# Scaling the exponentials by their inverse sum on ScalarE ahead of the transposes, in the first attention layer of block 2

### What does this kernel compute?

```python
def global_attention(q, k, v, k_ctx, v_ctx):   # told in short: keys of the tokens and of the context side by side
    s = einsum(q, concat(k, k_ctx)) * HEAD_DIM ** -0.5
    p = softmax(s)                              # exp(s - max) / sum
    return einsum(p, concat(v, v_ctx))
...
        x = x + gate[:, None] * jnp.matmul(y, w_out[layer])
        if need_ctx:
            x_ctx = x_ctx + c_gate * jnp.matmul(y_ctx, w_out[layer])
```

### What was edited?

In the first layer of block 2 the spreading products, the copy to `spread` and the multiplication at the evacuation go away. VectorE inverts the sums of pair i in iteration i (one iteration earlier in its program), ScalarE then multiplies the two rows of exponentials in place by the inverse, behind `take_features` of the same iteration, and TensorE's transposes wait for that product. VectorE's evacuation of the outputs becomes a plain copy. The second layer stays as it was.

```diff
         def second(u):
-            pe.wait_ge(*probs_at(2 + l, u))
+            pe.wait_ge(*(probs_at(3, u) if l else (probs_scaled, u + 1)))
...
         def values(i):
-            pe.wait_ge(*pair_inverted.at(2 + l, i))
+            if l:
+                pe.wait_ge(*pair_inverted.at(3, i))
...
-            for side in range(2):
+            for side in range(2 if l else 0):
                 inverse = stat[:, (u + side) % 4, 3, 1:2].to_broadcast([P, DH])
                 ins = mm(o[side * DH:(side + 1) * DH, P:2 * P], inverse, ident[:, :], start=True, stop=True)
...
     # ScalarE
-        if i >= 2:
+        if l and i >= 2:
             spread_sums(i - 2)
...
         for key in ended_in[(2 + l, i)]:
             take_features(l, key)
+        if l == 0 and i < PAIRS:
+            act.wait_ge(*pair_inverted.at(2, i))
+            for u in (2 * i, 2 * i + 1):
+                row = S4[:, u % 4, 0:SEQ if U[u][2] >= TILES else N4]
+                A_(row, row, ACT.Copy, scale=stat[:, u % 4, 3, 1:2]).then_inc(probs_scaled, 1)
...
     # VectorE
+        if l == 0:
+            dve.wait_ge(*filled("o", 2, i))
+            run(V.tensor_copy(dst, o[:, 0:P]), emptied("o", 2, i))
+            return
...
-            if 1 <= i <= PAIRS:
+            if l and 1 <= i <= PAIRS:
                 invert_sums(i - 1)
...
             if i < PAIRS:
                 splits.due("s", 2 + l, 2 * i + 1)
+                if l == 0:
+                    invert_sums(i)
                 finish_gates(i)
```

More of the change, by code:

```diff
@@ L458, in two_blocks @@
         pair_inverted = Signal(sem("pair_inverted"), soft_pairs + [(l, i) for l in (2, 3) for i in range(len(units_of_block2(l - 2)) // 2)])
-        sum_spread = Signal(sem("sum_spread"), soft_pairs + [(l, i) for l in (2, 3) for i in range(len(units_of_block2(l - 2)) // 2)])
+        sum_spread = Signal(sem("sum_spread"), soft_pairs + [(3, i) for i in range(len(units_of_block2(1)) // 2)])
+        probs_scaled = sem("probs_scaled")
         stick_summed = Signal(sem("stick_summed"), sticks)
@@ L1140, in values @@
                                 v = nv[:, b, h * DH:(h + 1) * DH]
-                            mm(o[side * DH:(side + 1) * DH, 0:P], v, PT2[:, side, n * P:(n + 1) * P], start=n == 0, stop=n == len(blocks) - 1)
-                    for side in range(2):
+                            ins = mm(o[side * DH:(side + 1) * DH, 0:P], v, PT2[:, side, n * P:(n + 1) * P],
+                                     start=n == 0, stop=n == len(blocks) - 1)
+                    for side in range(2 if l else 0):
                         inverse = stat[:, (u + side) % 4, 3, 1:2].to_broadcast([P, DH])
@@ L1735, in attention2 @@
                         take_high(A_(oT3r[:, 0], o3T, ACT.Copy), "o3")
-                spread_sums(PAIRS - 1)
+                if l:
+                    spread_sums(PAIRS - 1)
             act.wait_ge(*gained_sum.at(5))
@@ L2428, in take_values @@
                     dst = {"G": o2T, "W": o3T, "N": y3T}[kind][:, h // 2, t * P:(t + 1) * P]
-                    dve.wait_ge(*sum_spread.at(2 + l, i))
-                    run(V.tensor_tensor(dst, o[:, 0:P], spread[:, :], ALU.mult), emptied("o", 2 + l, i))
+                    if l == 0:
+                        dve.wait_ge(*filled("o", 2, i))
+                        run(V.tensor_copy(dst, o[:, 0:P]), emptied("o", 2, i))
+                        return
+                    dve.wait_ge(*sum_spread.at(3, i))
+                    run(V.tensor_tensor(dst, o[:, 0:P], spread[:, :], ALU.mult), emptied("o", 3, i))
                 def finish_gates(i):
```

### What does the profiler show before the change?

One profiled execution on the slowest core, in us unless ns is written; L12 is line 12 of the kernel. 1 busy time (PEld: TensorE's weight loads), 2 busy tenths in 40 slices (PEclk: granted clock), 3 DMA queues, 4 the chain that ended last, 5 costly groups with the idle time before them and its releaser, 6 DMA issues.

```text
span 1415.3 us, 21087 instructions
## 1 busy us (share of the span) xinstructions
PE 1393.4 (98%) x8200; PEld 1133.2 (80%) x8200; DVE 878.1 (62%) x1589; ACT 754.9 (53%) x1252; POOL 126.2 (9%) x138
## 2 busy tenths in 40 slices
PE   7999999999999999999999999999999999999998
PEld 6887777799988788777789988877777757888886
DVE  4555667666544455556866666568654477768665
ACT  5545786455434454578545555344546532453883
POOL 3042000000000000000000000000213242011220
PEclk9999999999999999999999999999999999999999
DMA  9675336697655675433679756435324201174210
GB/s 316 237 162 145 123 120 248 198 259 218 198 189 179 217 248 170 138 111 115 222 219 284 200 180 201 160 115 150 89 50 115 82 30 46 47 229 119 91 31 30
DMA packets 184338, 222.24 MB, mean 157 GB/s; under 512 B 6939, under 2 KB 103765, under 8 KB 184240
## 3 DMA queue, kind: packets, MB, share of 16 engines
q1 hardware_dynamic: 179376, 211.65, 47.6%
q0 software_dynamic: 3824, 9.24, 3.1%
q10 hardware_dynamic: 1040, 0.00, 0.0%
HBM read 217.85 MB, written 3.03 MB: 156 GB/s over the span
## 4 chain that ended last, share of the span: by engine, by line
PE 93%; DVE 4%; DMA 1%; ACT 1%; POOL 1%; issue 1%; SPq 0%; DVEq 0%; ACTq 0%
PE bank L635 25%; PE bank L637 25%; PE bank L636 25%; PE bank L1141 2%; PE bank L1117 2%; PE bank L1104 2%; PE bank L722 1%; PE bank L652 1%; DMA raw<-in_w_up 1%; DVE w_low L1889 1%; PE bank L786 1%; PE bank L872 1%; PE bank L908 1%; PE bank L665 1%; PE bank L1281 1%
## 5 line engine op out<-in xcount | busy, mean ns | idle before, releaser
L1889 DVE TENSOR_TENSOR w_low<-raw,w_high 128x1024 fp32r<-128x1024 f32 x344 | 413.0, 1212 | 283.7 <-ACT w_high L1423 279.2
L1423 ACT ACTIVATE w_high<-raw 128x1024 fp32r<-128x1024 f32 x352 | 365.3, 1047 | 321.4 <-PE bank L637 249.0
L635 PE MATMUL bank<-w_high,acts_r 128*128 128x512 f32 (+1 forms) x848 | 339.0, 400 | 3.3 <-DVE w_low L1889 2.4
L637 PE MATMUL bank<-w_high,acts_r 128*128 128x512 f32 (+1 forms) x848 | 330.0, 389 | 0.0
L636 PE MATMUL bank<-w_low,acts_r 128*128 128x512 f32 (+1 forms) x848 | 329.9, 389 | 0.0
L635 PE MATMUL bank<-acts_r,w_high 128*128 128x256 f32 (+1 forms) x736 | 228.1, 310 | 1.7 <-DVE arena L2361 1.3
L637 PE MATMUL bank<-acts_r,w_low 128*128 128x256 f32 (+1 forms) x736 | 224.1, 304 | 0.0
L636 PE MATMUL bank<-acts_r,w_high 128*128 128x256 f32 (+1 forms) x736 | 223.8, 304 | 0.0
L635 PEld LDWEIGHTS bank<-w_high,acts_r 128*128 128x128 f32 x848 | 159.8, 188 | 48.1 <-issue 9.4
L637 PEld LDWEIGHTS bank<-w_high,acts_r 128*128 128x128 f32 x848 | 159.7, 188 | 36.7
L636 PEld LDWEIGHTS bank<-w_low,acts_r 128*128 128x128 f32 x848 | 159.9, 189 | 32.6 <-issue 0.2
(11 more groups left out here) (322 smaller groups left out, 1610.5 us busy)
## 6 DMA issues: line engine op xcount, KB each, us to landing
raw<-in_w_in SPq DMA_DIRECT2D x69, 1024.0 KB, 5.2
raw<-in_w_up SPq DMA_DIRECT2D x64, 512.0 KB, 6.9
raw<-in_w_down SPq DMA_DIRECT2D x32, 1024.0 KB, 5.0
raw<-in_w_ada SPq DMA_DIRECT2D x24, 1024.0 KB, 7.8
raw<-in_w_in SPq DMA_DIRECT2D x34, 512.0 KB, 5.2
raw<-in_w_o SPq DMA_DIRECT2D x8, 1024.0 KB, 7.8
raw<-in_w_out SPq DMA_DIRECT2D x8, 1024.0 KB, 5.1
raw<-in_w_out_c SPq DMA_DIRECT2D x4, 768.0 KB, 5.1
```

The costliest lines, as they stand in the source:

```text
L635: mm(o, lh, rh, start=start, stop=False)
L637: return mm(o, ll, rh, start=False, stop=stop)
L1423: run(A_(high, src, ACT.Copy), (high_ready, n + 1))
L1889: run(V.tensor_tensor(low, src, high.bitcast(F32), ALU.subtract), split_done(n))
```

### How fast was the old version?

| | |
|---|---|
| time, median of 3 runs | 1416.58 us (1414.93 to 1416.75) |
| the profiled execution's own time | 1417.11 us |
| its span | 1415.3 us |
| TensorE matmul busy | 1393.4 us, 98% |
| VectorE busy | 878.1 us, 62% |
| ScalarE busy | 754.9 us, 53% |
| GpSimd busy | 126.2 us, 9% |
| chain that ended last, by engine | PE 93%, DVE 4%, DMA 1%, ACT 1%, POOL 1%, issue 1% |
| mean granted TensorE clock | 0.998 |

### Faster or slower?

Run time went up by 0.82%.

The changed kernel takes 1428.39 us (median of 4 runs, 1426.52 to 1429.88) against 1416.46 us before (4 runs beside it): ratio 1.0082, 95% interval 1.0069 to 1.0095. It is slower by 11.9 us. The profiled execution's span is 1428.0 us.

The account below looks back on a forecast made before the run. TensorE was taken as the bound, busy for all 20.00 us of 1080 to 1100 us. Terms: -4.0 + 6.6 + 2.0 + 1.4 + 1.2 + 0.8 = +8.0, giving 1424.6 us, range 1419.5 to 1430.

Parts of the forecast that it names:

- The removed products: TensorE, 16 pairs: dropping four spreading records a pair saves 0.25 us of weight loads each, 4.0 us in all.
- Six sigmoid pairs: Pairs whose group takes the sigmoid: TensorE stalls 0.95 to 1.25 us at the transposes, costing 6.6 us for six.
- handing over: Handing over, counted once as a term of the sum: adds some 0.8 us.
- The last pair: Last sigmoid pair, with no scores between filler and transposes: TensorE's stall costs 2.0 us.
- The convolution pairs: Nine pairs whose group takes the convolution: stalls of 0.1 to 0.2 us, 0.8 in the first, 1.4 us together.
- The late feature: One ScalarE feature began 2.6 us late; if it recurs it now costs 2.4 us, half counted as 1.2.
- The way to the other side: ScalarE's scalings run ahead of the transposes after all; only the removed products count: 1412.6 us; chance of faster 0.08.

### Why was the prediction right, and where its sizes were off?

The main cause of the 11.9 us: in ScalarE's program the two scalings of a pair stand behind the gate feature of the same iteration, whose group closes only at the end of TensorE's filler, and TensorE comes to the transposes of the scaled rows about 1.6 us later (0.6 us in the last pair), while feature and scalings take ScalarE 2.8 to 3.2 us where the group is a gate. With the same scalings put ahead of the feature, the kernel took 1413.63 us instead of 1428.39, and was faster than before (ratio 0.9974, 0.9963 to 0.9985).

The forecast was 1424.6 us, slower, within 1419.5 to 1430; the time came out at 1428.39, in the upper part of the range. Its mechanism held: TensorE stalls at the transposes, most where ScalarE takes a gate. Its sum was 8.0 us; the stage (the 16 pairs, from ScalarE's first feature in them to the one behind the last) grew by 12.2 us, from 128.68 to 140.86. What the scalings cost is taken as the changed kernel's stage less that of the kernel with the scalings left out (140.86 less 125.34 us, 15.5 us, where the forecast had 12.0). The terms:

- **The removed products, forecast 4.0 us.** Measured 3.3 us in the stage (128.68 to 125.34), 3.5 us by the ratio of the whole (0.9975, 0.9966 to 0.9985). The direction and the place were right, the term 0.7 too high: it took, from one pair, the whole 0.25 us from the first of the four weight loads to the end of the last as time that comes back, and only 0.21 us a pair did.
- **Six sigmoid pairs, forecast 6.6 us, with 0.8 for handing over in all pairs.** Measured 7.9 us (iterations 9 to 14, 55.06 less 47.14). TensorE's idle time before the transposes was 0.93 to 1.24 us a pair, against 0.95 to 1.25 forecast; most of the rest is the wait for the second row, which the transposes' record takes in (0.84 us instead of 0.66). With the handing over the forecast had 7.4, so 0.5 too little. The scaling's length was mis-sized. It was taken as 0.6 us for 512 columns after the gate's first exponential, whose scale is a constant, and as 0.35 for 256; with a scale read per partition, one takes 0.71 us (0.49 for 256), and two take 1.32 and 0.90. The Trainium skill, page "ScalarE: Activation LUTs", section "What ACT_TABLE_LOAD costs", states that a [128,1] operand for the bias brings an activation to about 280 ns plus 0.833 ns a column; worked out from the page, that is, as an estimate, 0.71 us for 512 and 0.49 us for 256, and the trace agrees with both for an operand for the scale.
- **The last pair, forecast 2.0 us.** Measured 3.8 us (10.48 less 6.69). The stall was as forecast: TensorE idle for 1.91 us. What the sum lacked is the clock: behind the stall eight filler matmuls stood 0.40 to 0.43 us from the next instead of 0.23, with a granted clock of 0.68 over the 5 us, and the filler took 7.31 us instead of 5.69. With the last pair's scalings alone put first, stall and low clock both went (6.69 us for the iteration, 1424.45 us for the kernel). The Trainium skill says in "TensorE: Matmul & The Clock Gate", section "HAM oscillation — how this bites in real kernels", that idle gaps between bursts of matmuls bring the clock down in mid-kernel. The trace agrees in kind at this place: the granted clock was 1.00 up to the gap of 1.91 us and 0.50 over 1127 to 1130 us behind it. It also shows that a gap is not the only way down. In the kernel before TensorE was busy all through 1143 to 1154 us, and behind 32 small products (128x1 each, 1144.97 to 1148.46 us) the granted clock was 0.50 from 1149 to 1152 us.
- **The convolution pairs, forecast 1.4 us for nine.** Measured 1.4 us in the six of iterations 0 to 5 (49.64 less 48.24), 0.8 of it in the first; the other three lie in the stretch of the next term. The forecast's own parts, 0.8 for the first and 0.1 to 0.2 for each of the others, make 1.6 to 2.4 us and not 1.4.
- **The late feature, forecast 2.4 us if it recurs, half counted.** One convolution feature had begun 2.6 us after its group closed in the kernel before. It was late again and cost 2.4 us, with what small stalls iterations 6 to 8 had besides (25.68 less 23.27): 1.2 us were missing by counting it half. In the kernel before this delay of ScalarE cost nothing, as TensorE waited for nothing behind it.
- **The way to the other side, 1412.6 us.** It asked for scalings that run ahead of the transposes after all. They did so once they stood ahead of the feature in the program, and the kernel then took 1413.63 us.

What stays open: why that one feature of ScalarE starts late. The profile puts its wait of 3.6 to 6.3 us down to something remote, in the kernel before as in the changed one and in three of the four variants; in the variant without scalings it started on time (1048.44 us), and other instructions of ScalarE and VectorE had such a wait instead. A transfer of 1024 KB issued around there took 15.4 us to land in the kernel before, where the median of its kind is 5.1, and 12.9 us in the changed one, so ScalarE was not alone in being held. No run was made on it.

### What carries over to other kernels?

An instruction's place in its engine's program is part of its latency: before work is moved to a mostly idle engine (ScalarE was 53% busy here), see what stands ahead of it there, and when that in turn is released. Here the input was ready 1.3 to 1.9 us before the feature's group closed, and putting two instructions ahead of the one that waits turned 11.9 us of loss into 3.7 us of gain. A new edge into the bound engine also makes every hidden delay upstream visible, so look through the trace for late starts that cost nothing so far.

### What was not expected of the hardware?

A stall of TensorE of 1.91 us at the last pair was followed by eight filler matmuls at about half clock, 1.6 us lost, while one of 1.83 us in the same execution was not. In two variants stalls of 1.99 us (scalings of the last pair alone put first) and 2.88 us (most of the gate feature put behind the scalings) were, with five and eleven such matmuls. So in these profiles a stall near 2 us cost its own length and sometimes 1 to 2.5 us more.

Length alone does not decide it. Ahead of the stage, where the change does nothing, TensorE has two gaps with short work between them, 1.56 or 1.79 us and then 1.28 us. The clock fell behind them in five of the six profiles and stayed full in the sixth. The changed kernel, and then the variant with most of the gate feature behind the scalings (timeline, then windows of the two):

```profile
984.28 0.80 PE L636 MATMUL bank<-acts_r,w_high 128*128 128x512 f32 x1 [1.28 <-DVE arena L2370]
...
980.00:990.00 10.00, 7.16 (x25) 5.30 (x24) 9.34 (x17) 3.71 (x8) 0.00 (x0) 0.67 0.05 14
...
980.00:990.00 10.00, 8.13 (x40) 5.80 (x40) 9.82 (x20) 4.49 (x8) 0.00 (x0) 1.00 0.28 81
```

The kernel before had 0.83 there, so a comparison of two single profiles can be off by some us through this alone; the stages above are compared from a mark behind it.

The nine runs of the variant with most of the gate feature behind the scalings scattered over 11.3 us, against 3.2 us for the 21 runs of the kernel before. The mean granted clock was 0.999 in its fastest run and 0.994 in its slowest. As an estimate, a mean lower by 0.005 over a span of 1417 us is 7 us of work at full clock, so most of that scatter goes with the clock; in which stretches of the kernel it was lost is known for the one profiled run only.
